# First weight quarters on ScalarE's queue, and the next weight columns split in smaller steps around x tile 2

## The chip, the cores and the metric

The kernel runs on 8 cores of one Trainium2 chip. Each core computes 128 of the 1024 tokens of the output. The metric is the device time of the slowest core in microseconds. Three runs of the kernel before gave a median of 465.26 us, from 465.03 to 465.67. Every core has its own TensorE (matrix products), VectorE, ScalarE, GpSimd and SyncE. DMAs are issued here from SyncE's queue and, for a few of them, from ScalarE's.

## The reference

One layer of a hybrid decoder. Its first step is what matters here: a root mean square norm of x, then one projection to all the head groups' inputs.

```python
def rms_norm(x, w):
    xf = x.astype(jnp.float32)
    y = xf * lax.rsqrt(jnp.mean(xf * xf, axis=-1, keepdims=True) + EPS)
    return (y * w.astype(jnp.float32)).astype(x.dtype)
...
        h = rms_norm(x, ln_mix[l])
        (fq, fk, fv, ff, sz, sxbc, sdt, gq, gk, gv, ga, gr, hq, hf, hi, hg) = split_columns(h @ w_in[l], IN_SPLITS)
        ...
        x = x + mixed @ w_out[l]
        x = x + memory_cross_attention(rms_norm(x, ln_xattn[l]), mem_n, xa_wq[l], xa_wkv[l],
                                       xa_wo[l], xa_qn[l], xa_kn[l])
        x = x + conv_glu_ffn(rms_norm(x, ln_ffn[l]), ffn_w_up[l], ffn_conv_w[l], ffn_conv_b[l], ffn_w_down[l])
```

x is 1024 tokens by 1024 features. The mixers need keys, values and states of all earlier tokens, so each core projects all 1024 tokens for these, and its own 128 tokens for the rest.

## The kernel before

**The products.** x comes transposed, as 8 tiles of 128 features by 1024 tokens, called x tile 0 to 7 here. A weight tile ("item") is 128 output features wide; its 1024 columns are 8 blocks of 128, one for each x tile. A product in near full precision is made of three fast ones: x and w are each split in a rounded part (`x_hi`, `w_hi`) and a remainder (`x_lo`, `w_lo`), and TensorE adds hi by hi, hi by lo and lo by hi.

**The start.** While x arrives, TensorE works on items 1 and 2 together: step k (k from 0 to 7) multiplies x tile k with both items, two halves of 512 tokens each, 12 matmuls in all, and a "small" item with 32 columns by an unsplit product of 4 instructions (`small_part`). Step k needs columns 128k to 128k+128 of the two items. Then comes the sum over features of the squares of x by a product with ones (L2035), and items 3 to 8 one after another, whose weights GpSimd splits.

**Who prepares.** For each x tile ScalarE makes `x_hi` (L1683), which also applies the norm's gain, and later the square (L1693). VectorE makes `x_lo` (L1801) and sums the squares (L1814, `x_sum`). The two engines also split items 1 and 2 (`w_hi` L1687, `w_lo` L1807): columns 0 to 255 first, which serve steps 0 and 1, and the remaining 768 right behind x tiles 1 and 2. All of this runs in an order that is written out by hand on each engine, and the engines tell each other through counting semaphores.

**The ring.** Loads land in a ring of 6 slots. x tiles 0, 1, 2 are in slots 0, 3, 4; items 1 and 2 in slots 1 and 2; the small weights in slot 5. x tiles 3 to 7 follow in slots 0 to 4, and the next item in slot 5. SyncE issues the loads in the order of one list and waits before each until its slot is free (`freed`): a slot that held an x tile is free when the small product, the remainder and the square of it are done; a slot that held item 1 or 2 when the last part of that item is split (`w_split`). So x tile 3 waits for x tile 0, x tile 4 for item 1, x tile 5 for item 2, x tile 6 for x tile 1, x tile 7 for x tile 2. A wait holds all the DMAs behind it in the list.

**What follows the start.** When the sum of squares is done, ScalarE makes the inverse root, VectorE clears the first results out of PSUM, and TensorE runs on with items 3 to 8, the core's own projections, the mixers and the rest of the layer.

Of the kernel before, what the change touches and what calls it, by code (L numbers as in the profile page):

```python
# [26 lines left out]
T = 1024  # L27
KT = D // P
# [36 lines left out]
EARLY, EARLY_AT = 4, 4  # L65
# [4 lines left out]
NI, NW = len(ITEMS), len(OWNED)  # L70
# [9 lines left out]
R_O = R_KV_LATE + KV_LATE  # L80
R_UP = R_O + KT
# [14 lines left out]
def ring_of_val(i):  # L96
    return R_UP + 2 * i + 1


def ring_of_item(n):  # L100

    return (5, 1, 2)[n] if n < 3 else KT + n


def ring_of_x(k):
    return (0, 3, 4)[k] if k < 3 else k + 3
# [52 lines left out]
def build_program(nc):  # L159
    dram = lambda n, s: nc.dram_tensor(n, s, F32, kind="ExternalInput").ap()  # L160
    place_d = dram("place", (P, P))
    xT, xown, wall = dram("xT", (KT, P, T)), dram("xown", (P, KT, NX)), dram("wall", (R_END - KT, P, T))
# [4 lines left out]
    with ExitStack() as ctx:  # L167
# [3 lines left out]
        def E(name):  # L171
            if name not in sems:
                sems[name] = ctx.enter_context(nc.semaphore(name))
            return sems[name]
# [20 lines left out]
        RING = sb("ring", [P, SLOTS, T])  # L195
# [122 lines left out]

        def w_split(w):

            return (E("w_lo"), (3, 4, 5)[w]) if w < 3 else (E("w_split"), w - 2)


        TGROUPS = [(s, t0, t1) for s in ("f0", "f1", "gk", "b", "x0", "x1") for t0, t1 in ((0, 4), (4, NPT))]
# [789 lines left out]
        def down_split(f):  # L1114

            return (E("down_mm"), f + 1) if f < DOWN_PLAIN else (E("down_lo"), f - DOWN_PLAIN + 1)
# [8 lines left out]
        def pe_tail(pe, split_matmuls, kv):  # L1125
# [106 lines left out]
            def val(j):  # L1232

                if j == 0:
                    pe.wait_ge(E("x_lo"), KT + 2)
                elif j == 1:
                    pe.wait_ge(E("x2_rs"), 2)
                else:
                    pe.wait_ge(E("v_out"), 3 * KT + j - 1)
                width = OWN * GROUPS[j][2]  # L1240
                each = T // width
                for q in range(KT // each):
                    i = 4 * j + q
                    pe.wait_ge(E("w_lo"), 5 + i + 1)
                    hi, lo = val_weights(i)
                    for c in range(each):
                        k, cols = each * q + c, slice(width * c, width * c + width)
                        mm = split_matmuls(val_bank(j)[:, 0:width], HXH[:, k, :], HXL[:, k, :], hi[:, cols], lo[:, cols], k == 0, k == KT - 1)
                    mm.then_inc(E("v_mm"), 1)
# [24 lines left out]
            for f in range(NF):  # L1274
# [10 lines left out]
                for h in range(2):  # L1285
                    c = slice(512 * h, 512 * h + 512)
# [137 lines left out]
        def dve_tail(dve, link):  # L1424
# [54 lines left out]
            dve.wait_ge(E("x_hi"), KT + 2)  # L1479
            dve.tensor_tensor(HXL[:], HX[:, :, HALO:NO], HXH[:].bitcast(F32), ALU.subtract).then_inc(E("x_lo"), 1)  # L1480
            for i in range(2):
                dve.wait_ge(E("w_hi"), 4 + i + 1)
                dve.tensor_tensor(val_weights(i)[1], slot(ring_of_val(i)), val_weights(i)[0].bitcast(F32), ALU.subtract).then_inc(E("w_lo"), 1)
            dve.wait_ge(E("x2_rs"), 2)

# [8 lines left out]

            def val_lo(i):

                dve.wait_ge(E("w_hi"), 4 + i + 1)
                hi, lo = val_weights(i)
                dve.tensor_tensor(lo, slot(ring_of_val(i)), hi.bitcast(F32), ALU.subtract).then_inc(E("w_lo"), 1)

# [86 lines left out]
        @block.sync  # L1587
        def _(sp):
            x_tiles = [ring_of_x(k) for k in range(KT)]

            def weight_tile(i):

                return (None, 1, 2, None, None, 0)[i] if i < 6 else i - KT

            def freed(i):

                if i in x_tiles:
                    sp.wait_ge(E("sm_mm"), x_tiles.index(i) + 1)
                    sp.wait_ge(E("x_lo"), x_tiles.index(i) + 2)
                    sp.wait_ge(E("x_sq"), x_tiles.index(i) + 1)  # L1600
                elif i < R_OWN:
                    sp.wait_ge(*w_split(weight_tile(i)))
                elif i < R_V:
                    sp.wait_ge(E("w_used"), i - R_OWN + 1)
                elif i < R_MEM:
                    sp.wait_ge(*w_split(W_V + i - R_V))
                elif i < R_KV:
                    sp.wait_ge(E("m_lo"), KT // 2 * (i - R_MEM + 1))
                    sp.wait_ge(E("m_sq"), i - R_MEM + 1)
                elif i < R_OUT:  # L1610
                    sp.wait_ge(*w_split(W_KV + i - R_KV))
                elif R_KV_LATE <= i < R_O:
                    sp.wait_ge(*w_split(W_KV + N_KV + i - R_O))
                elif i < R_UP:
                    sp.wait_ge(E("w_used"), NW + i - R_OUT + 1 - (KV_LATE if i >= R_O else 0))
                elif i < R_DOWN:
                    f, value = divmod(i - R_UP, 2)
                    sp.wait_ge(*((E("w_lo"), 5 + f + 1) if value else (E("w_used"), NW + 3 * KT + f + 1)))
                else:
                    sp.wait_ge(*down_split(i - R_DOWN))  # L1620

            sp.dma_start(RING[:, 0, 0:512], xT[0][:, 0:512]).then_inc(E("first_x"), 16)
            sp.dma_start(RING[:, 1:3, 0:256], wall[1:3].rearrange("n p c -> p n c")[:, :, 0:256]).then_inc(E("first_w"), 16)
            for i in (0, 5, 3, 1, 2, 4, *range(6, R_O + EARLY_AT), *range(R_UP, R_UP + EARLY), *range(R_O + EARLY_AT, R_O + 6),
                      *range(R_UP + EARLY, R_UP + MORE_SLOTS), R_O + 6, R_O + 7, *range(R_UP + MORE_SLOTS, R_END)):
                s, _, before = place(i)
                if before is None:

                    sp.wait_ge(*((E("y_mm"), 3) if i < R_UP + EARLY else (E("o_mm"), KT)))
                elif before >= 0:  # L1630
                    freed(before)
                src = xT[x_tiles.index(i)] if i in x_tiles else wall[weight_tile(i)]
                c0, c1 = {0: (512, T), 1: (256, T), 2: (256, T), 5: (0, 256)}.get(i, (0, T))
                sp.dma_start(slot(i)[:, c0:c1], src[:, c0:c1]).then_inc(loaded[s], 16)
                if i == x_tiles[-1] + 1:
                    sp.dma_start(PLACE[:], place_d).then_inc(E("inputs"), 16)
                    sp.dma_start(PAR[:, KT:N_PAR], par_d[:, KT:N_PAR]).then_inc(E("inputs"), 16)
                    sp.dma_start(XR[:], xown).then_inc(E("inputs"), 16)
                    sp.dma_start(CON[:], const_d).then_inc(E("inputs"), 16)
                    sp.dma_start(S[0:64, 2, :], valid_d).then_inc(E("inputs"), 16)  # L1640
            tail_stores(sp)

        def got(eng, i):
            s, times, _ = place(i)
            eng.wait_ge(loaded[s], 16 * (times + 1))
# [26 lines left out]
        def _(act):  # L1672
# [12 lines left out]
            def w_hi(n, c):  # L1685

                act.activation(WH[:, n % 2, c], slot(ring_of_item(n))[:, c], ACT.Copy).then_inc(E("w_hi"), 1)  # L1687
# [5 lines left out]
                act.activation(square_at(k), slot(ring_of_x(k)), ACT.Square).then_inc(E("x_sq"), 1)  # L1693

            act.dma_start(PAR[:, 0:KT], par_d[:, 0:KT]).then_inc(E("params"), 16)
            act.preload_act_table_set(LN_EXP)
            act.wait_ge(E("params"), 16)
            act.wait_ge(E("first_x"), 16)
# [6 lines left out]
            for k in range(1, KT):  # L1705
                got(act, ring_of_x(k))
                x_hi(k, slice(0, T))
                if k < 3:
                    got(act, ring_of_item(k))
                    w_hi(k, slice(256, T))  # L1710
                x_square(k - 1)
            x_square(KT - 1)

# [75 lines left out]
        def _(dve):  # L1789
# [14 lines left out]
            def w_lo(n, c, count):  # L1804

                dve.wait_ge(E("w_hi"), count)
                dve.tensor_tensor(WL[:, n % 2, c], slot(ring_of_item(n))[:, c], WH[:, n % 2, c].bitcast(F32), ALU.subtract).then_inc(E("w_lo"), 1)  # L1807
# [23 lines left out]
               .then_inc(E("w_lo"), 1)  # L1831
            for k in range(1, KT):
                x_lo(k, slice(0, T))
                if k < 3:
                    w_lo(k, slice(256, T), 2 + k)
                if k >= 3:
                    x_sum(k - 2)
            x_sum(KT - 2)
# [134 lines left out]
        def _(pe):  # L1973
# [41 lines left out]
            for k in range(KT):  # L2015
                if k:
                    small_part(k)
                for n in (1, 2):
                    if k == 0:
                        pe.wait_ge(E("w_lo"), n)  # L2020
                        for h in range(2):
                            pe.wait_ge(E("x_lo"), 1 + h)
                            item_part(n, k, (h,))
                        continue
                    if k == 2:
                        pe.wait_ge(E("w_lo"), 3 + n)
                    pe.wait_ge(E("x_lo"), k + 2)
                    item_part(n, k)
                if k == 0:
                    small_part(k)  # L2030
# [22 lines left out]
            for m in range(NW):  # L2053
# [3 lines left out]
                lead, n = (0, NX) if OWNED[m] == "c" else (LEAD, NO)  # L2057
# [128 lines left out]
```

## Time and profile before

| | us |
|---|---|
| median of 3 runs | 465.26 (465.03 to 465.67) |
| profiled execution, time | 465.0 |
| its span on the slowest core (core 4) | 463.1 |
| spans of the 8 cores | 461.3 to 463.1 |
| TensorE busy | 449.3 (97%) |
| VectorE busy | 281.8 (61%) |
| ScalarE busy | 184.1 (40%) |
| GpSimd busy | 109.1 (24%) |

The span runs from the first to the last instruction of a core. A busy share says how much of it an engine works; the times at which an engine stands idle, and for what, are in its timeline. In a row of a timeline the first number is the start in us from the span's start, the second the duration, and the square bracket at the end, where there is one, holds the idle time ahead of the instruction and what ended it.

### The profile page before, as it was taken

How to read it: one execution, taken by the hardware profiler on the slowest of the kernel's cores; microseconds unless marked ns; L12 is line 12 of the kernel's file. 1: busy time of each engine (PE TensorE's matmuls, PEld its weight loads, DVE VectorE, ACT ScalarE, POOL GpSimd, SP SyncE). 2: the span in 40 equal slices, each digit the busy share in tenths (PEclk: the TensorE clock that was granted, in tenths of full speed). 3: DMA queues.
4: the chain of work that ended last, by engine and by line, in shares of the span. 5: the costliest groups of instructions: out<-in, count | busy, mean ns of one | idle time of the engine just before them, and what ended most of it. 6: DMA issues, size and time to landing. Idle time of an engine off the chain costs nothing.

```text
span 463.1 us, 7880 instructions; the slowest of 8 cores (461.3 to 463.1 us)
## 1 busy us (share of the span) xinstructions
PE 449.3 (97%) x3256; PEld 390.3 (84%) x3256; DVE 281.8 (61%) x458; ACT 184.1 (40%) x314; POOL 109.1 (24%) x82
## 2 busy tenths in 40 slices
PE   2999999999999999999999999999999999999996
PEld 2667688888989999999988778998799999999685
DVE  2595599988146210186884962444535777887684
ACT  3762345322204322258113033242415555554672
POOL 0036014310061323334266850203411000000000
PEclk9999999999999999999999999999999999999999
DMA  7798101110893111143114331989759999999871
GB/s 185 203 272 311 49 1 47 45 45 4 264 270 100 47 47 45 47 138 89 39 58 137 92 95 44 266 264 260 255 166 315 312 337 320 329 321 319 245 246 47
DMA packets 22163, 77.30 MB, mean 167 GB/s; under 512 B 2606, under 2 KB 3248, under 8 KB 22128
## 3 DMA queue, kind: packets, MB, share of 16 engines
q1 hardware_dynamic: 21952, 76.79, 54.1%
q8 instruction: 26, 0.43, 0.4%
q14 instruction: 9, 0.07, 0.0%
q10 hardware_dynamic: 144, 0.00, 0.0%
q0 software_dynamic: 32, 0.00, 0.0%
HBM read 76.26 MB, written 0.52 MB: 166 GB/s over the span
## 4 chain that ended last, share of the span: by engine, by line
PE 91%; DVE 4%; DMA 3%; issue 1%; ACT 1%; SPq 0%; DVEq 0%; ACTq 0%
PE psum L1976 18%; PE psum L1977 17%; PE psum L1978 17%; PE psum L1134 9%; PE psum L1229 9%; PE psum L2059 5%; DMA ring<-xT 3%; PE psum L1191 1%; PE psum L1281 1%; DVE key_max L1025 1%; PE psum L625 1%; PE psum L1148 1%; PE psum L1212 1%; PE psum L434 1%; PE psum L667 1%
## 5 line engine op out<-in xcount | busy, mean ns | idle before, releaser
L1663 POOL TENSOR_SCALAR w_hi<-ring 128x1024 fp32r<-128x1024 f32 x28 | 31.3, 1117 | 199.3 <-PE psum L1978 114.2
L1665 POOL TENSOR_TENSOR w_lo<-ring,w_hi 128x1024 fp32r<-128x1024 f32 x28 | 70.4, 2514 | 2.3
L1976 PE MATMUL psum<-x_hi,w_hi 128*128 128x512 f32 x128 | 53.2, 416 | 8.5 <-DVE w_lo L1807 6.4
L1976 PE MATMUL psum<-w_hi,x_hi 128*128 128x256 f32 x192 | 54.2, 282 | 0.0
L1977 PE MATMUL psum<-w_lo,x_hi 128*128 128x256 f32 x192 | 53.6, 279 | 0.0
L1978 PE MATMUL psum<-w_hi,x_lo 128*128 128x256 f32 x192 | 53.6, 279 | 0.0
L1977 PE MATMUL psum<-x_lo,w_hi 128*128 128x512 f32 x128 | 51.4, 402 | 0.0
L1978 PE MATMUL psum<-x_hi,w_lo 128*128 128x512 f32 x128 | 51.3, 401 | 0.0
L1976 PEld LDWEIGHTS psum<-x_hi,w_hi 128*128 128x128 f32 x128 | 24.5, 192 | 18.9 <-DVE w_lo L1807 6.3
L1976 PEld LDWEIGHTS psum<-w_hi,x_hi 128*128 128x128 f32 x192 | 36.1, 188 | 0.3 <-issue 0.2
L1977 PEld LDWEIGHTS psum<-w_lo,x_hi 128*128 128x128 f32 x192 | 36.1, 188 | 0.3 <-issue 0.2
L1978 PEld LDWEIGHTS psum<-w_hi,x_lo 128*128 128x128 f32 x192 | 36.1, 188 | 0.0
L1978 PEld LDWEIGHTS psum<-x_hi,w_lo 128*128 128x128 f32 x128 | 24.6, 192 | 6.0
L1977 PEld LDWEIGHTS psum<-x_lo,w_hi 128*128 128x128 f32 x128 | 24.6, 192 | 5.6 <-issue 0.2
L414 DVE SCALAR_TENSOR_TENSOR mem_lo<-ring,params,mem_hi 128x256 fp32r<-128x256 f32 x8 | 5.8, 797 | 30.6 <-ACT mem_hi L341 30.6
L1229 PE MATMUL psum<-gained,more_ring 128*128 128x130 f32 x192 | 22.8, 274 | 0.0
L1229 PEld LDWEIGHTS psum<-gained,more_ring 128*128 128x128 f32 x192 | 22.3, 190 | 0.3
L2059 PE MATMUL psum<-x_gain,ring 128*128 128x130 f32 (+1 forms) x192 | 21.8, 275 | 0.0
L2059 PEld LDWEIGHTS psum<-x_gain,ring 128*128 128x128 f32 x192 | 21.7, 190 | 0.1
L1976 PE MATMUL psum<-mem_hi,w_hi 128*128 128x256 f32 x64 | 19.3, 302 | 0.0
L1229 PE MATMUL psum<-gained,ring 128*128 128x130 f32 x160 | 19.2, 274 | 0.0
L1229 PEld LDWEIGHTS psum<-gained,ring 128*128 128x128 f32 x160 | 18.7, 190 | 0.2
(377 smaller groups left out, 1003.8 us busy)
## 6 DMA issues: line engine op xcount, KB each, us to landing
ring<-wall SPq DMA_DIRECT2D x96, 512.0 KB, 6.3
more_ring<-wall SPq DMA_DIRECT2D x36, 512.0 KB, 8.5
ring<-xT SPq DMA_DIRECT2D x7, 512.0 KB, 6.2
ring<-wall SPq DMA_DIRECT2D x2, 384.0 KB, 9.6
const<-consts SPq DMA_DIRECT2D x1, 646.5 KB, 10.1
x_own<-xown SPq DMA_DIRECT2D x1, 532.0 KB, 8.3
ring<-xT SPq DMA_DIRECT2D x2, 256.0 KB, 4.6
out<-out_sb SPq DMA_DIRECT2D x2, 256.0 KB, 2.2
```

The source lines that it names most:

```text
L414: dve.scalar_tensor_tensor(MTL[:, k, :], quad(slot(R_MEM + j))[:, c, :], par(P_MEM, k), MTH[:, k, :].bitcast(F32), ALU.mult, ALU.subtract)\
L434: mm = pe.matmul(PS[4 + j], B64, KSQ[:, j // 2, 512 * (j % 2):512 * (j % 2) + 512], start=True, stop=True)
L625: mm = pe.matmul(score_bank(i, hh)[:, at:at + NO], K[r, p, P * t:P * t + P], ow(f"fq{p}")[r, :], start=True, stop=True)
L667: mm = pe.matmul(PS[2][:, 32 * i:32 * i + 32], HKN[:, f, n, :], HQX[:, f, n, :, :], start=True, stop=True)
L1134: mm = pe.matmul(tail_bank(n)[:, 0:NO], weights(ring + n)[:, k, :], rhs(k), start=i == 0, stop=i == KT - 1)
L1229: mm = pe.matmul(gate_bank(f), weights(ring_of_gate(f))[:, k, :], HX[:, k, :], start=k == 0, stop=k == KT - 1)
L1663: pool.tensor_scalar(hi, slot(ring), 1.0, 1.0, ALU.mult, ALU.mult).then_inc(E("w_rounded"), 1)
L1665: pool.tensor_tensor(lo, slot(ring), hi.bitcast(F32), ALU.subtract).then_inc(E("w_split"), 1)
L1976: pe.matmul(out, hi_w, hi_x, start=first, stop=False, **form)
L1977: pe.matmul(out, hi_w, lo_x, start=False, stop=False, **form)
L1978: return pe.matmul(out, lo_w, hi_x, start=False, stop=last, **form)
L2059: mm = pe.matmul(own_bank(m)[:, 0:n], weights(R_OWN + m)[:, k, :], XO[:, k, lead:NX], start=k == 0, stop=k == KT - 1)
```

## The change

Three things are changed in the start.

- The DMA of the first 256 columns of items 1 and 2 is issued by ScalarE, behind its DMA of the norm's gains, and no longer by SyncE.
- The remaining 768 columns are loaded in two steps. Columns 256 to 511 of both items come by one DMA (semaphore `next_w`) ahead of x tile 2, and columns 512 to 1023 by one DMA each behind x tile 2.
- They are split in smaller steps too. Columns 256 to 511 of both items are split behind x tile 1, columns 512 to 1023 of item 1 behind x tile 2, and those of item 2 behind x tile 3. `w_lo` and `w_hi` count two more, so every later wait on them has its number raised by 2. TensorE waits for splits ahead of steps 2 and 4, where it waited ahead of step 2 alone.

```diff
@@ w_split
-            return (E("w_lo"), (3, 4, 5)[w]) if w < 3 else (E("w_split"), w - 2)
+            return (E("w_lo"), (3, 6, 7)[w]) if w < 3 else (E("w_split"), w - 2)
@@ SyncE
             sp.dma_start(RING[:, 0, 0:512], xT[0][:, 0:512]).then_inc(E("first_x"), 16)
-            sp.dma_start(RING[:, 1:3, 0:256], wall[1:3].rearrange("n p c -> p n c")[:, :, 0:256]).then_inc(E("first_w"), 16)
-            for i in (0, 5, 3, 1, 2, 4, *range(6, R_O + EARLY_AT), *range(R_UP, R_UP + EARLY), *range(R_O + EARLY_AT, R_O + 6),
+            for i in (0, 5, 3, 4, 1, 2, *range(6, R_O + EARLY_AT), *range(R_UP, R_UP + EARLY), *range(R_O + EARLY_AT, R_O + 6),
...
+                if i == 4:
+                    sp.dma_start(RING[:, 1:3, 256:512], wall[1:3].rearrange("n p c -> p n c")[:, :, 256:512]).then_inc(E("next_w"), 16)
                 src = xT[x_tiles.index(i)] if i in x_tiles else wall[weight_tile(i)]
-                c0, c1 = {0: (512, T), 1: (256, T), 2: (256, T), 5: (0, 256)}.get(i, (0, T))
+                c0, c1 = {0: (512, T), 1: (512, T), 2: (512, T), 5: (0, 256)}.get(i, (0, T))
@@ ScalarE
             act.dma_start(PAR[:, 0:KT], par_d[:, 0:KT]).then_inc(E("params"), 16)
+            act.dma_start(RING[:, 1:3, 0:256], wall[1:3].rearrange("n p c -> p n c")[:, :, 0:256]).then_inc(E("first_w"), 16)
...
-                if k < 3:
-                    got(act, ring_of_item(k))
-                    w_hi(k, slice(256, T))
+                if k == 1:
+                    act.wait_ge(E("next_w"), 16)
+                    w_hi(1, slice(256, 512))
+                    w_hi(2, slice(256, 512))
+                elif k < 4:
+                    got(act, ring_of_item(k - 1))
+                    w_hi(k - 1, slice(512, T))
@@ VectorE
-                if k < 3:
-                    w_lo(k, slice(256, T), 2 + k)
+                if k == 1:
+                    w_lo(1, slice(256, 512), 3)
+                    w_lo(2, slice(256, 512), 4)
+                elif k < 4:
+                    w_lo(k - 1, slice(512, T), 3 + k)
@@ TensorE
-                    if k == 2:
-                        pe.wait_ge(E("w_lo"), 3 + n)
+                    if k == 2 or k == 4:
+                        pe.wait_ge(E("w_lo"), 1 + k + n)
```

SyncE's queue at the start of the program, before (`ring<-xT` is an x tile or half of it, `ring<-wall` a weight load):

```order
L1622 DMA ring<-xT 128x512
L1623 DMA ring<-wall 128x2x256
L1634 DMA ring<-xT 128x512
L1634 DMA ring<-wall 128x256
L1634 DMA ring<-xT 128x1024
L1634 DMA ring<-wall 128x768 x2
L1634 DMA ring<-xT 128x1024 x6
```

And in the changed kernel:

```order
L1622 DMA ring<-xT 128x512
L1635 DMA ring<-xT 128x512
L1635 DMA ring<-wall 128x256
L1635 DMA ring<-xT 128x1024
L1632 DMA ring<-wall 128x2x256
L1635 DMA ring<-xT 128x1024
L1635 DMA ring<-wall 128x512 x2
L1635 DMA ring<-xT 128x1024 x5
```

The quarters have left the second place, and x tile 2, which was the first of the six x tiles in a row, stands ahead of both last weight loads.

VectorE's work from the remainder of x tile 1 on, before (`w_lo` are splits of items 1 and 2, `scratch` the sum of squares):

```order
L1801 SCALAR_TENSOR_TENSOR x_lo<-ring,params,x_hi 128x1024
L1807 TENSOR_TENSOR w_lo<-ring,w_hi 128x768
L1801 SCALAR_TENSOR_TENSOR x_lo<-ring,params,x_hi 128x1024
L1807 TENSOR_TENSOR w_lo<-ring,w_hi 128x768
L1801 SCALAR_TENSOR_TENSOR x_lo<-ring,params,x_hi 128x1024
L1814 TENSOR_TENSOR scratch<-fgk 128x1024
L1801 SCALAR_TENSOR_TENSOR x_lo<-ring,params,x_hi 128x1024
```

And in the changed kernel:

```order
L1807 SCALAR_TENSOR_TENSOR x_lo<-ring,params,x_hi 128x1024
L1813 TENSOR_TENSOR w_lo<-ring,w_hi 128x256 x2
L1807 SCALAR_TENSOR_TENSOR x_lo<-ring,params,x_hi 128x1024
L1813 TENSOR_TENSOR w_lo<-ring,w_hi 128x512
L1807 SCALAR_TENSOR_TENSOR x_lo<-ring,params,x_hi 128x1024
L1813 TENSOR_TENSOR w_lo<-ring,w_hi 128x512
L1820 TENSOR_TENSOR scratch<-fgk 128x1024
L1807 SCALAR_TENSOR_TENSOR x_lo<-ring,params,x_hi 128x1024
```

The last split now stands behind the remainder of x tile 3; before, both items were split when x tile 2 was done. ScalarE's order moved in the same way.

## Rows read from the trace of the kernel before

**Rows 1.** The page's head: span of the slowest core.

```profile
span 463.1 us, 7880 instructions; the slowest of 8 cores (461.3 to 463.1 us)
```

**Rows 2.** The list of cores, with the granted clock of TensorE.

```profile
core 0: 462.7 us, clock 0.998
...
core 4: 463.1 us, clock 1.000
...
core 7: 462.7 us, clock 1.000
```

**Rows 3.** Timeline of TensorE, core 4: start, duration, line, tiles, shape, idle time before.

```profile
9.79 0.79 PE L1976 MATMUL psum<-x_hi,w_hi 128*128 128x512 f32 x1 [1.79 <-DVE x_lo L1801]
...
13.61 1.07 PE L1996 MATMUL psum<-ring,small_w 128*32 128x256 f32 x16
...
22.18 0.50 PE L1976 MATMUL psum<-x_hi,w_hi 128*128 128x512 f32 x1 [0.37 <-DVE x_lo L1801]
...
29.31 0.50 PE L1976 MATMUL psum<-x_hi,w_hi 128*128 128x512 f32 x1
...
39.35 1.88 PE L2035 MATMUL psum<-scratch,ones 128*128 128x512 f32 x4
```

**Rows 4.** Timeline of ScalarE, core 4: roundings of x tiles 0, 3, 5.

```profile
8.23 0.72 ACT L1683 ACTIVATE x_hi<-ring,params 128x512 fp32r<-128x512 f32 x1 [2.39 <-DMA ring<-xT]
...
19.66 1.15 ACT L1683 ACTIVATE x_hi<-ring,params 128x1024 fp32r<-128x1024 f32 x1 [1.80 <-DMA ring<-xT]
...
24.02 1.16 ACT L1683 ACTIVATE x_hi<-ring,params 128x1024 fp32r<-128x1024 f32 x1 [0.28 <-DMA ring<-xT]
```

**Rows 5.** Timeline of VectorE, core 4: two splits, x tiles 3 and 5, last sums.

```profile
5.87 0.42 DVE L1807 TENSOR_TENSOR w_lo<-ring,w_hi 128x256 fp32r<-128x256 f32 x1 [0.73 <-ACT w_hi L1687]
...
17.41 0.95 DVE L1807 TENSOR_TENSOR w_lo<-ring,w_hi 128x768 fp32r<-128x768 f32 x1
20.84 1.28 DVE L1801 SCALAR_TENSOR_TENSOR x_lo<-ring,params,x_hi 128x1024 fp32r<-128x1024 f32 x1 [2.48 <-ACT x_hi L1683]
...
25.51 1.28 DVE L1801 SCALAR_TENSOR_TENSOR x_lo<-ring,params,x_hi 128x1024 fp32r<-128x1024 f32 x1
...
31.39 6.73 DVE L1814 TENSOR_TENSOR scratch<-scratch,fgk 128x1024 f32<-128x1024 f32 x3
```

**Rows 6.** Timeline of SyncE's queue, core 4: issues of x tiles 0 (second half), 3, 5.

```profile
1.64 0.46 SPq L1634 DMA_DIRECT2D ring<-xT  x1
...
14.31 0.33 SPq L1634 DMA_DIRECT2D ring<-xT  x1
...
18.39 0.33 SPq L1634 DMA_DIRECT2D ring<-xT  x1
```

**Rows 7.** Issue to landing, x tiles 3 and 4, cores 0 to 7 in turn.

```profile
DMA to landing us min/median/max: 4.4/4.8/5.3
...
DMA to landing us min/median/max: 3.4/3.8/4.3
...
DMA to landing us min/median/max: 3.5/4.0/4.4
...
DMA to landing us min/median/max: 4.2/4.7/5.2
...
DMA to landing us min/median/max: 5.3/5.8/6.2
...
DMA to landing us min/median/max: 4.0/5.0/6.1
...
DMA to landing us min/median/max: 3.3/4.4/5.4
...
DMA to landing us min/median/max: 5.1/5.5/6.0
```

**Rows 8.** Timelines of VectorE and TensorE, core 7: remainder of x tile 3, sum of squares.

```profile
20.07 1.28 DVE L1801 SCALAR_TENSOR_TENSOR x_lo<-ring,params,x_hi 128x1024 fp32r<-128x1024 f32 x1 [2.33 <-ACT x_hi L1683]
...
38.58 1.88 PE L2035 MATMUL psum<-scratch,ones 128*128 128x512 f32 x4
```

More of the change, by code:

```diff
@@ L1243, in val @@
                     i = 4 * j + q
-                    pe.wait_ge(E("w_lo"), 5 + i + 1)
+                    pe.wait_ge(E("w_lo"), 7 + i + 1)
                     hi, lo = val_weights(i)
@@ L1481, in dve_tail @@
             for i in range(2):
-                dve.wait_ge(E("w_hi"), 4 + i + 1)
+                dve.wait_ge(E("w_hi"), 6 + i + 1)
                 dve.tensor_tensor(val_weights(i)[1], slot(ring_of_val(i)), val_weights(i)[0].bitcast(F32), ALU.subtract).then_inc(E("w_lo"), 1)
@@ L1495, in val_lo @@
             def val_lo(i):
-                dve.wait_ge(E("w_hi"), 4 + i + 1)
+                dve.wait_ge(E("w_hi"), 6 + i + 1)
                 hi, lo = val_weights(i)
@@ L1617, in freed @@
                     f, value = divmod(i - R_UP, 2)
-                    sp.wait_ge(*((E("w_lo"), 5 + f + 1) if value else (E("w_used"), NW + 3 * KT + f + 1)))
+                    sp.wait_ge(*((E("w_lo"), 7 + f + 1) if value else (E("w_used"), NW + 3 * KT + f + 1)))
                 else:
```

## The prediction

> **What bounds the kernel now.** Read the head of the page first: the span of the slowest core is 463.1 us [rows 1], and the program took 465.0 us, so 1.9 us lie around the span. TensorE works in nearly all of the span, so a gain can only come from a stretch in which it waits. The list of cores comes next: core 4 is the slowest with 463.1 us, cores 0 and 7 have 462.7 [rows 2]; whatever shortens core 4 alone stops paying after 0.4 us. Then the timeline of TensorE on core 4 [rows 3], where the reader is to see four things. Its work of step 0 has a hole until 9.79 us; step 0 is done with the small product at 13.61; step 3 begins at 22.18 after 0.37 us of idle time; and from there TensorE runs without a wait through step 5 (29.31) to the sum of squares (L2035) at 39.35. After that nothing depends on the loads of the start, so the remaining 423.8 us are a constant that is shifted as a whole.
>
> Who is late in the start is in the timelines of ScalarE and VectorE [rows 4, 5]. ScalarE gets the second half of x tile 0 at 8.23, rounds it, VectorE makes the remainder, TensorE goes on at 9.79: that transfer bounds step 0. x tile 3 lands at 19.66, its remainder starts at 20.84, and TensorE waits for that at 22.18. x tile 5 lands at 24.02, again just ahead of an idle ScalarE; its remainder starts at 25.51, long before step 5 needs it. Last, VectorE's sums of squares end at 31.39 + 6.73 = 38.12, and TensorE wants the total at 39.35. So 1.23 us of slack on core 4 is all that separates VectorE's chain from TensorE's.
>
> That chain is fed by a loop. SyncE may load x tile 3 only when slot 0 is free, at 14.31, when TensorE's small product of step 0 is over [rows 6]; x tiles 4 and 5 go into the slots of items 1 and 2 and wait for the remainders of those two tiles (w_lo). Tile 5 was issued at 18.39, when the 768 last columns of item 2 had been split.
>
> **The change, part by part.**
>
> *The first quarters on ScalarE's queue.* SyncE issues one DMA less ahead of the second half of x tile 0, which went out at 1.64 [rows 6] and now goes at 1.17: 0.47 us sooner. Its landing at 8.23 is 6.6 us after its issue, and 768 KB have to come in by then in either order. The transfers bound it, not the issue. ScalarE issues at 1.17, where SyncE issued the same quarters. The extra issue on ScalarE delays only the table load, covered by the wait for its first data. Bounds: a gain of the whole 0.47 us, or a loss of the same size if the quarters now take turns with x. I take 0. The Trainium skill ("DMA: Bandwidth & Descriptors", section "Issuing engines are not separate DMA queues") says that such a split saves the time of the issue alone, since all queues feed the same 16 engines; by that rule the gain could not be over 0.47, and the sum would be that much lower at best.
>
> *Next quarters and x tile 2 ahead of the halves.* x tile 2 had 2688 KB of loads up to its end, now 2176 KB, so it lands up to 2 us earlier. On core 4 nothing waited for it: step 2 needed no wait. Two splits of 768 columns become two of 256 and two of 512, two instructions more on each of ScalarE and VectorE. VectorE's 256 columns took 0.42 us and 768 took 0.95 [rows 5], so 512 lie between, at 0.68. In the wait for x tile 3 (VectorE was idle 2.48 us ahead of 20.84) the extra ones cost nothing.
>
> *The last half of item 2 behind x tile 3.* This is the part that I think decides. The split of its last 512 columns stands after x tile 3's on both engines, and x tile 5 goes into its slot. So x tile 5 can no longer be issued before x tile 3 has landed and been split. Step by step on core 4:
> - x tile 3 is issued and lands as before: remainder starts at 20.84 and takes 1.28: 22.1.
> - The split of 512 columns takes 0.68, less about 0.1 by which neighbours overlap on this engine: 22.7. ScalarE's part of it, rounding 512 columns right behind x tile 3's, lies under VectorE's remainder.
> - x tile 5 is issued at 22.7, not 18.39: 4.3 us later. x tiles 6 and 7 and everything behind them stand after it in SyncE's queue and go out later too, in one burst.
> - From issue to landing, x tile 3, which also met an empty queue, took 4.4, 3.4, 3.5, 4.2, 5.3, 4.0, 3.3 and 5.1 us on the eight cores [rows 7]; the first number of each row. The median is 4.1. x tile 5 lands at 26.8, not 24.02.
> - Between landing and the start of the remainder lie 1.18 us (19.66 to 20.84): 28.0, not 25.51. It ends at 29.2; step 5 on TensorE starts at 29.31. Just hidden.
> - From the start of that remainder to the end of the sums VectorE took 38.12 - 25.51 = 12.6 us without idle time, the last three sums with 6.73 us in it. The new chain ends at 28.0 + 12.6 = 40.6. TensorE wants it at 39.35: a wait of 1.3 us where there was none.
>
> So of the 2.5 us by which that remainder is late, 1.2 were slack and 1.3 reach TensorE. Bounds from rows 7: with a landing of 3.3 us, as the best core had, the wait is 0.5; with 5.3, as the worst had, step 5 waits too and the loss is 2.5. GpSimd's next split is released when TensorE is through step 7, at about 39.3, and can get in ahead of the last sum: the three sums with 6.73 us in rows 5 show that these engines hold each other up, and I put one more microsecond at most on that.
>
> *Issue of x tile 4* waits for the first 512-column split behind x tile 2, so it goes out some 1.6 us later. Behind tile 3 it took up to 6.2 us to land (the third number of a row in [rows 7]); alone it takes some 4 and is here by 21, while step 4 starts midway between 22.18 and 29.31. In exchange x tile 3 has the DMA engines to itself. That may shorten its landing, of which 5.3 us on core 4 is the worst of eight: 0 to 1 us. I take 0.2, which also removes half of the wait of 0.37 at step 3.
>
> *The sum.* Core 4: 463.1 + 1.3 - 0.2 = 464.2 of span. Core 7, the same way: its remainder of x tile 3 starts at 20.07 [rows 8], issue of tile 5 at 21.9, landing 26.0, remainder 27.2, end 39.8, TensorE ready at 38.58: 1.2 later, 463.9. So the slowest core gives 464.2, with 1.9 around it 466.1 against its own 465.0, +1.1. That execution was 0.26 us faster than the median of the runs, 465.26. Added to the median it is 466.4. I say 466.3.
>
> **The rivals.**
>
> *Hidden (no change).* If landings shorten to the best that rows 7 show, since fewer transfers are in flight, x tile 3 takes 4.3 on core 4 and x tile 5 takes 3.3: issue 21.7, landing 25.0, end 26.2 + 12.6 = 38.8, before TensorE comes (38.98, as the 0.37 is gone too). Then only the 0.37 is won, cores 0 and 7 lead, 464.6 by the profile, 464.9 by the median. For it: four cores have landings of 4.0 or less. Against: the slowest core sets the time, and it is enough that one of eight has two long landings.
>
> *Taking turns (slower still).* The first quarters no longer stand behind the first half of x tile 0 but beside it. If they land only with the second half, at 8.2, ScalarE rounds them first, then the x half, and TensorE has the first half's three products left to do: its second group comes 0.8 us after 9.79. With the late chain this is 467.1. The Trainium skill, same page, section "Queues, rings and completion order", says that each DMA engine alternates between its queues packet by packet, which would do just this; no row here shows two large transfers on two queues.
>
> *Faster.* The mechanism is the second half of x tile 0: with 256 KB less ahead of it in its own queue it lands at about 6.9, not 8.23, and closes 1.3 of the 1.79 us of TensorE's hole ahead of 9.79. Core 4 starts 1.3 us sooner, all loads behind move up with it, and the chain at L2035 is late by no more than that. It wins if the half lands over 1 us sooner on the slow cores and the loop is hidden as in the first rival: 464.0. Against it: the same 768 KB must come, and cores 0 and 7 do not start at 9.79, so they lead after 0.4 us.
>
> **How the numbers follow.** Late sums of squares, the forecast: 0.46, with 465.7 to 467.0 as its own range. Hidden: 0.28. Taking turns: 0.13. Faster: 0.13. About 0.2% (0.93 us) is what a measurement of this kernel can tell from no change: under 464.33 is faster, over 466.19 slower. Of the forecast's 0.46 a quarter, 0.11, lies below 466.19; with the 0.28 of the hidden case that makes 0.39 for the same. The other 0.35 and the turns' 0.13 make 0.48 for slower, and faster is 0.13. The range must reach the hidden case below and the turns above: 464.5 to 467.4.
>
> **What would show it.** SyncE's issue of x tile 5 between 20 and 23 us on all cores, at the heels of a 512-column remainder; x tile 5's landing near 26 to 27 on core 4; VectorE idle for about 2 us before that tile's remainder; and in TensorE's waits a new row, the sum of squares (its line in the new kernel is some lines lower) waiting for the sums on VectorE, 0.5 to 2 us on most cores. If that row is missing, the forecast's step is wrong. If TensorE's step 0 starts over 0.5 us away from 9.79 and the small product from 13.61, the first part was valued wrong. The forecast falls if landings of x tile 5 are near 3.3 us everywhere, or if the start moves by over 1 us on the slowest cores.

## The result, and the profile after

The changed kernel is slower. Its median is 467.25 us, that of the kernel before in the same measurement 465.12 us; the ratio is 1.0044, with a 95% interval of 1.0029 to 1.0059. That is 2.1 us, where the forecast was 466.3, about 1 us more than before. The profiled execution took 467.23 us. One execution of the six, in which the cores of one die ran at a lower clock, is left out of the ratio, as such executions are in all the ratios below.

The list of cores of the changed kernel, to be read beside [rows 2]:

```profile
core 0: 460.7 us, clock 1.000
core 1: 463.1 us, clock 0.999
core 2: 461.8 us, clock 0.998
core 3: 464.8 us, clock 1.000
core 4: 462.1 us, clock 0.998
core 5: 463.8 us, clock 0.999
core 6: 465.1 us, clock 0.998
core 7: 461.9 us, clock 1.000
```

The cores have moved apart. Before, all lay between 461.3 and 463.1 us. Now the fastest has 460.7, and the slowest, which alone sets the time, 465.1. Of each pair of neighbours (0 and 1, 2 and 3, 4 and 5, 6 and 7) one is at 462.1 or below, and the other at 463.1 or above.

What TensorE waited for in the first 60 us, core 6 (total us, times, longest):

```profile
PE psum L1985 <- DVE w_lo L1813: 8.8, 1, 8.8
PE psum L2044 <- DVE scratch L1820: 1.4, 1, 1.4
PE psum L1985 <- DVE x_lo L1807: 0.9, 1, 0.9
```

The first row is the wait for the first weights, at the start. The second row did not exist before: L2044 is the sum of squares (L2035 before), and it waits 1.4 us for VectorE's sums. Cores 1, 3 and 5 show the same row with 1.1, 1.3 and 1.0 us; cores 0, 2, 4 and 7 do not have it. The third row is step 5, which waits 0.9 us for the remainder of x tile 5; before, it did not wait on core 4.

The timelines of core 6 show the loop. SyncE's queue, issues of x tiles 3 and 5 (answer to [rows 6]):

```profile
14.25 0.33 SPq L1635 DMA_DIRECT2D ring<-xT  x1
...
21.35 0.33 SPq L1635 DMA_DIRECT2D ring<-xT  x1
```

VectorE, core 6, with start, duration, tiles and idle time before (answer to [rows 5]):

```profile
19.43 1.28 DVE L1807 SCALAR_TENSOR_TENSOR x_lo<-ring,params,x_hi 128x1024 fp32r<-128x1024 f32 x1 [2.51 <-ACT x_hi L1684]
20.63 0.69 DVE L1813 TENSOR_TENSOR w_lo<-ring,w_hi 128x512 fp32r<-128x512 f32 x1
...
28.43 1.28 DVE L1807 SCALAR_TENSOR_TENSOR x_lo<-ring,params,x_hi 128x1024 fp32r<-128x1024 f32 x1 [3.65 <-ACT x_hi L1684]
...
34.53 6.73 DVE L1820 TENSOR_TENSOR scratch<-scratch,fgk 128x1024 f32<-128x1024 f32 x3
```

ScalarE, core 6 (answer to [rows 4]): the first quarter of item 1 (columns 0 to 255), the second half of x tile 0, and x tile 5:

```profile
7.85 0.42 ACT L1688 ACTIVATE w_hi<-ring 128x256 fp32r<-128x256 f32 x1 [2.29 <-DMA ring<-wall]
8.18 0.71 ACT L1684 ACTIVATE x_hi<-ring,params 128x512 fp32r<-128x512 f32 x1
...
27.25 1.15 ACT L1684 ACTIVATE x_hi<-ring,params 128x1024 fp32r<-128x1024 f32 x1 [4.06 <-DMA ring<-xT]
```

TensorE, core 6 (answer to [rows 3]):

```profile
13.55 1.07 PE L2005 MATMUL psum<-ring,small_w 128*32 128x256 f32 x16
...
29.77 0.50 PE L1985 MATMUL psum<-x_hi,w_hi 128*128 128x512 f32 x1 [0.89 <-DVE x_lo L1807]
...
41.41 1.95 PE L2044 MATMUL psum<-scratch,ones 128*128 128x512 f32 x4 [1.44 <-DVE scratch L1820]
```

Read them in the order of time. The remainder of x tile 3 starts at 19.43; the split of item 2's last half follows and ends at 21.32; SyncE issues x tile 5 at 21.35. It is rounded at 27.25, and VectorE, which has stood idle for 3.65 us, makes its remainder at 28.43. TensorE's step 5 is 0.89 us late by then. VectorE's chain ends at 34.53 + 6.73 = 41.26, TensorE goes on at 41.41. The small product of step 0 at 13.55 is where it was on core 4 before (13.61), so of the 2.0 us between the two slowest cores nothing was lost up to there. This compares the slowest core with the slowest: core 6 itself had that product at 12.45 before, and over the cores it came at 12.40 to 13.80 before and at 11.77 to 13.56 now.

The span ended 465.1 - 41.41 = 423.7 us after the sum of squares, as on core 4 before (423.8). Nothing behind the start has changed.

### The profile page after: what moved, and what is told of

The parts are those of the page before. It is cut to its first block, busy times and chain, and to the rows that moved or that the text cites. A ratio compares the mean times of both kernels' runs of the same rounds, so it can differ in the third digit from the quotient of the medians.

```text
span 464.8 us, 7887 instructions; the slowest of 8 cores (460.7 to 465.1 us)
## 1 busy us (share of the span) xinstructions
PE 449.6 (97%) x3256; PEld 390.5 (84%) x3256; DVE 282.5 (61%) x460; ACT 184.2 (40%) x316; POOL 107.9 (23%) x82
## 4 chain that ended last, share of the span: by engine, by line
PE 87%; DVE 6%; DMA 3%; issue 2%; ACT 1%; ACTq 0%; DVEq 0%
PE psum L1985 17%; PE psum L1986 16%; PE psum L1987 16%; PE psum L1134 8%; PE psum L1229 8%; PE psum L2068 5%; DMA ring<-xT 2%; DVE scratch L1820 2%; PE psum L1191 1%; PE psum L1281 1%; DMA ring<-wall 1%; DVE key_max L1025 1%; PE psum L625 1%; PE psum L1148 1%; PE psum L1212 1%
## 5 line engine op out<-in xcount | busy, mean ns | idle before, releaser
L1807 DVE SCALAR_TENSOR_TENSOR x_lo<-ring,params,x_hi 128x1024 fp32r<-128x1024 f32 (+1 forms) x9 | 11.3, 1251 | 15.3 <-ACT x_hi L1684 15.3
## 6 DMA issues: line engine op xcount, KB each, us to landing
x_own<-xown SPq DMA_DIRECT2D x1, 532.0 KB, 10.3
```

What stands on the lines that cost most here:

```text
L1807: dve.scalar_tensor_tensor(XL[:, k, c], slot(ring_of_x(k))[:, c], par(P_LNM, k), XH[:, k, c].bitcast(F32), ALU.mult, ALU.subtract)\
```

## The experiments

Two theories stood at first. A: the loop through x tile 5's slot costs the time. B: the start does, the first quarters on ScalarE's queue. "The quarters" are columns 0 to 255 of items 1 and 2, and "the x half" is the second half of x tile 0. The first four kernels were run on one chip beside the kernel before (464.72 us there), the second four on another occasion (464.95 us), and the last kernel once, by itself. All differences in us below are against the kernel before of the same occasion, in medians.

### Both last halves split behind x tile 2

```diff
-                elif k < 4:
-                    got(act, ring_of_item(k - 1))
-                    w_hi(k - 1, slice(512, T))
+                elif k == 2:
+                    got(act, ring_of_item(1))
+                    w_hi(1, slice(512, T))
+                    got(act, ring_of_item(2))
+                    w_hi(2, slice(512, T))
```

VectorE's order is changed in the same way.

> The changed kernel, but ScalarE and VectorE split the last halves of both items behind x tile 2, so item 2's is no longer behind x tile 3. Theory A (the loop: x tile 5 waits for item 2's last split, its late landing makes the sums of squares late): x tile 5 is issued at 17 to 18.5 us again, TensorE's wait at the sum of squares is gone on all cores, time 464.6 to 465.4. Theory B (the start costs the time: the first quarters on ScalarE's queue land later): time stays at 466.8 to 467.5, and step 0 ends as late as in the changed kernel.

464.93 us, ratio 1.0005 (0.9997 to 1.0014): the loss is gone, with the first quarters still on ScalarE's queue. x tile 5 was issued at 15.2 to 16.8 us, even sooner than forecast (17 to 18.5), as x tile 2 and the halves are here sooner. No core waited for more than 0.04 us at the sum of squares. A holds. B as the cause of most of the loss falls.

### The quarters' queue alone

```diff
             act.dma_start(PAR[:, 0:KT], par_d[:, 0:KT]).then_inc(E("params"), 16)
+            act.dma_start(RING[:, 1:3, 0:256], wall[1:3].rearrange("n p c -> p n c")[:, :, 0:256]).then_inc(E("first_w"), 16)
```

This is the kernel before, with that DMA taken out of SyncE's queue.

> The kernel before with one edit: the first quarters of items 1 and 2 are issued by ScalarE's queue. Theory A: nothing later depends on it, the time is within 0.5 us of before (464.6 to 465.6); the second half of x tile 0 lands up to 1 us sooner and the quarters up to 1 us later, which cancel. Theory B: 466 to 467.3, as in the changed kernel.

465.27 us, ratio 1.0010 (1.0001 to 1.0019): 0.5 us slower, just clear of nothing and at the edge of what A allows. ScalarE's timeline on core 6 of this kernel shows how:

```profile
3.51 0.72 ACT L1682 ACTIVATE x_hi<-ring,params 128x512 fp32r<-128x512 f32 x1 [0.57 <-DMA params<-par]
7.21 0.42 ACT L1686 ACTIVATE w_hi<-ring 128x256 fp32r<-128x256 f32 x1 [2.98 <-DMA ring<-wall]
7.53 0.71 ACT L1682 ACTIVATE x_hi<-ring,params 128x512 fp32r<-128x512 f32 x1
```

ScalarE stood 2.98 us waiting for the quarters, and when it had rounded them the second half of x was there already: its row has no idle time. Before it was the other way round, 2.39 us of idle time ahead of the x half [rows 4]. On all eight cores, here and in the changed kernel, the quarters land behind the x half. Averaged over the cores of the changed kernel, the x half lands at 6.1 us, where it was 7.6 before, and the quarters at 7.2, where it was 6.1. The two shifts nearly cancel: the small product of step 0 starts at 13.3 us on average in this kernel, at 13.0 in the changed one and at 13.1 before. These are averages of one execution each, so the tenths say little.

### The order and the splits, with the quarters on SyncE

```diff
             sp.dma_start(RING[:, 0, 0:512], xT[0][:, 0:512]).then_inc(E("first_x"), 16)
+            sp.dma_start(RING[:, 1:3, 0:256], wall[1:3].rearrange("n p c -> p n c")[:, :, 0:256]).then_inc(E("first_w"), 16)
...
-            act.dma_start(RING[:, 1:3, 0:256], wall[1:3].rearrange("n p c -> p n c")[:, :, 0:256]).then_inc(E("first_w"), 16)
```

> The changed kernel with one edit taken back: the first quarters are issued by SyncE in second place, as before; order of loads and splits stay changed. Theory A: the loop is still there, x tile 5 is issued at 20 to 22.5 us, TensorE waits 0.5 to 2 us at the sum of squares on about half of the cores, time 466.8 to 467.6. Theory B: back to 465.0 to 465.4.

466.52 us, ratio 1.0041 (1.0029 to 1.0053). The time is 0.3 us under the range of A, and the loss is 1.8 us, about that of the whole change. x tile 5 was issued at 18.5 to 20.8, mostly ahead of the 20 to 22.5 that were forecast; four cores wait for the sums, 0.8 to 1.9 us. B falls for good as the cause of the loss.

### GpSimd's first split behind the sums

```diff
+            pool.wait_ge(E("x_sum"), KT - 1)
             for n in range(3, NI):
                 split(n, ring_of_item(n), n % 2)
```

> The changed kernel, but GpSimd waits with its first split (item 3) until VectorE's last sum of squares is done. It takes away the 3.3 us by which these two engines hold each other up. Theory A says x tile 5 stays late (issued at 20 to 22.5 us) but the last three sums take 3.5 us and not 6.7, the sums end at 38 us on the slowest core, and the wait at the sum of squares goes; item 3's split then ends at 40.5 to 42, so TensorE may wait there by up to 1 us: time 465.3 to 466.5. Theory B: no change, 467.2, or slower.

465.58 us, ratio 1.0018 (1.0007 to 1.0029). x tile 5 is about as late as in the changed kernel (issued at 19.0 to 21.6, there at 20.0 to 21.4), yet over half of the loss is gone. VectorE on core 5, the slowest, and GpSimd there:

```profile
28.39 1.29 DVE L1808 SCALAR_TENSOR_TENSOR x_lo<-ring,params,x_hi 128x1024 fp32r<-128x1024 f32 x1 [3.31 <-ACT x_hi L1685]
...
34.26 3.88 DVE L1821 TENSOR_TENSOR scratch<-scratch,fgk 128x1024 f32<-128x1024 f32 x3
...
38.23 1.05 POOL L1664 TENSOR_SCALAR w_hi<-ring 128x1024 fp32r<-128x1024 f32 x1 [36.96 <-DVE scratch L1821]
```

The remainder of x tile 5 starts at 28.39, as late as on core 6 of the changed kernel, but the last three sums take 3.88 us in place of 6.73, and end at 38.14. GpSimd's rounding takes 1.05 us here. Alone, neither engine is slow; beside each other both take longer. TensorE reaches the sum of squares at 39.77 and does not wait. What is left of the loss is the late step 5 on that core (1.0 us), and on core 2 0.5 us of waiting for GpSimd's split.

### The order of loads alone

This is the kernel with the quarters on SyncE, and with both last halves split behind x tile 2 as in the first experiment.

> The changed kernel with two parts taken back: the first quarters on SyncE in second place, and item 2's last half split behind x tile 2. What is left is the new order of loads with the next quarters. Theory A (only the late split costs): x tile 5 issued at 16.5 to 18.5 us, no wait at the sum of squares. Theory C (the order of loads with quarters on SyncE lets step 0 end sooner, as its small product at 12.2 us on average against 13.1 in the kernel before suggests): 464.0 to 464.5, faster than before by 0.3 to 0.8 us. Rival D (that start was the chance of one execution): 464.5 to 465.1, as before.

465.02 us, ratio 1.0001 (0.9990 to 1.0013). Theory C, that this version is faster than before, falls. The reason is not that the early start was the chance of one execution, as D had it: in this profile too the small product of step 0 comes early on average, at 12.5 us against 13.1 before (12.2 in the third experiment). But on core 3, the slowest, it comes at 14.31, later than on any core before (13.80), and the slowest core sets the time. Whether the start is really sooner, two profiles do not settle. x tile 5 was issued at 15.8 to 16.7, a little sooner than expected. That x tile 2 comes sooner is worth nothing, since nothing waited for it.

### The gate alone

```diff
+                if i == ring_of_x(5):
+                    sp.wait_ge(E("x_lo"), 5)
```

> The version with both last halves split behind x tile 2 and the quarters on ScalarE's queue (464.93 us), plus one wait: SyncE issues x tile 5 only when the remainder of x tile 3 is done. Splits stay early, so this is the late issue alone. Theory A: x tile 5 issued at 19.5 to 22 us, TensorE waits 0.3 to 1.5 us at the sum of squares, time 465.8 to 466.8, the whole loss less the 0.6 us by which the split itself held up the issue and VectorE. Rival E (the place of the split on VectorE and ScalarE costs, not the issue): 464.7 to 465.2.

466.29 us, ratio 1.0031 (1.0019 to 1.0043), where the version without the wait had 1.0005. So some 0.26% or 1.2 us come from the late issue of x tile 5, and of the loads that stand behind it in the queue, by itself, with every split in its early place. The two kernels were measured on different occasions, each ratio is uncertain by 0.1%, and the effect is clear of that. TensorE's waits on the slowest core, core 1:

```profile
PE psum L1990 <- DVE w_lo L1817: 9.1, 1, 9.1
PE psum L2049 <- DVE scratch L1824: 1.3, 1, 1.3
```

The same row as in the changed kernel is back. The other 0.13% (0.6 us) fit the 0.69 us that the split takes on VectorE between x tile 3 and the sums, which both delays the issue and lengthens the chain. That again is the difference of two such ratios, and here it is no larger than their uncertainty: this part is not shown.

### The small product of step 0 between the items

The version with the new order of loads alone, and on TensorE `small_part(0)` ahead of item 2's part of step 0, on ScalarE `x_square(0)` ahead of x tile 1.

> The version of the first of these four (new order of loads, quarters on SyncE, early splits), and TensorE does the small product of step 0 between the two items and ScalarE squares x tile 0 ahead of x tile 1, so that slot 0 is free sooner: x tile 3 issued at 11.5 to 12.5 us, not 13 to 14.5. Theory A: x tile 3 is no bound for the slow core any more (wait at step 3 gone on all cores), 0 to 0.4 us under the version without it: 463.8 to 464.6. Rival: the earlier load competes with x tile 2 and the halves, step 2 waits: 464.5 to 465.5.

465.24 us, ratio 1.0007 (0.9999 to 1.0016). x tile 3 was issued at 10.3 to 11.4 us, over 2 us sooner, and took 4.8 us to land on average where the others had 3.5: it now meets the loads of x tile 2 and of the halves. Nothing is won: in the version without this edit no core waited at step 3, so x tile 3 was no bound there. The time lies in the range of the rival, but its mechanism is not seen either, as no core waits at step 2. The slowest core of the profiled execution does not bear on this: core 6 had no wait in the steps, and spent 426.3 us from the sum of squares to the end, where the other seven spent 423.3 to 424.0. As an attempt to beat the kernel before it failed.

### The changed kernel once more

> The changed kernel itself, beside the others on one chip. Theory A: 466.3 to 467.3, the wait at the sum of squares on about half of the cores, and on those x tile 5 takes over 5 us to land while the other core of the pair has it in under 4.

467.06 us, ratio 1.0044 (1.0029 to 1.0058), the same loss on another occasion: 2.0 us by that ratio. Cores 1, 3, 5 and 7 wait 1.2 to 1.5 us at the sum of squares, and on these x tile 5 took 4.9 to 5.5 us (one of them stayed under the 5 that were expected), on their neighbours 3.2 to 3.6.

### One load at a time

```diff
+                if i == ring_of_x(6):
+                    sp.wait_ge(loaded[place(ring_of_x(5))[0]], 16 * (place(ring_of_x(5))[1] + 1))
```

> The changed kernel, but SyncE issues x tile 6, and all behind it, only when x tile 5 has landed. This is not to be faster; it shows what makes x tile 5 land late on one core of each neighbouring pair (0 and 1, 2 and 3, 4 and 5, 6 and 7): 5.0 to 5.9 us on the core that issues it second, 3.1 to 3.6 on the first. Theory P (the first core's burst of x tiles 5, 6, 7 and the next item takes the bandwidth): with no burst, x tile 5 lands in 3.2 to 4.3 us on all cores. Rival Q (the second core is slow by itself): 5 us and more stay on one core of each pair. Time 467 to 469, as x tile 6 then comes late by about 3 us.

From issue to landing, x tile 5, cores 0, 1, 3 and 5 of the changed kernel (each row is one transfer):

```profile
DMA to landing us min/median/max: 3.1/3.1/3.1
...
DMA to landing us min/median/max: 5.0/5.0/5.0
...
DMA to landing us min/median/max: 5.9/5.9/5.9
...
DMA to landing us min/median/max: 5.6/5.6/5.6
```

Cores 3 and 6 have the same 5.9. And in this kernel, cores 0, 2 and 4:

```profile
DMA to landing us min/median/max: 3.2/3.2/3.2
...
DMA to landing us min/median/max: 3.3/3.3/3.3
...
DMA to landing us min/median/max: 3.8/3.8/3.8
```

Core 1 has 3.2 as well, and cores 3, 5, 6 and 7 have 3.3. So no core is slow by itself: Q falls. The long landings go when neither core of a pair has a burst behind x tile 5. A core's own burst alone does not make them, since the four quick cores of the changed kernel have one too. So P holds as far as the neighbour's burst is the cause. Its mechanism, that the burst takes the bandwidth, is another matter. Here are the DMA engines of the changed kernel's cores 2 and 3 in steps of 1 us from their issue of x tile 5, at 20.09 and 21.12. The last two numbers of a row are the busy share of the core's DMA engines and the GB/s that they moved (the ones before them are of TensorE: its busy time, its instructions and the granted clock). Core 2, second and third step (in its first step they moved nothing):

```profile
21.09:22.09 1.00, 1.00 (x5) 1.00 0.73 233
22.09:23.09 1.00, 1.00 (x6) 1.00 1.05 406
```

Core 3, first to fourth step:

```profile
21.12:22.12 1.00, 1.00 (x11) 1.00 0.00 0
22.12:23.12 1.00, 1.00 (x5) 1.00 0.00 0
23.12:24.12 1.00, 1.00 (x6) 1.00 0.17 61
24.12:25.12 1.00, 1.00 (x9) 1.00 1.02 377
```

The DMA engines of core 3 do not run at a low rate at first, they stand still, and later run at about the rate of core 2. From the issue of x tile 5 to its first packet the four quick cores of the changed kernel took 0.9 to 1.1 us and the four late cores 1.8 to 2.7; from there to landing 2.2 to 2.5 and 3.2 to 3.6. So of the 2.3 us that the late cores have more on average, 1.3 pass before any data moves. With the gate of this kernel all eight need 0.9 to 1.3 us to the first packet. What the two cores share at that point no run shows.

The one execution took 466.99 us, the low end of what was expected; it has no comparison of its own. x tile 6 is late instead: core 1 waits 2.6 us for its sums.

## Why the prediction was right, and where its sizes were off

*The first quarters.* Taken as 0, with 0.47 us either way. Alone they cost 0.5 us (1.0001 to 1.0019), so the value was at the bound; but the first experiment, with the same queue, had no loss clear of nothing (0.9997 to 1.0014), so in the sum for the changed kernel 0 may well stand. The reason was wrong in part: I let the transfers bound the x half in either order. Its landing did move, by 1.5 us to the front, and the quarters' by 1.1 to the back. The rival "taking turns" is nearer to what happened: the quarters were overtaken. It was not quite right either, since it let them land with the x half, and its price of 0.8 was too high for the 0.5 measured; that the early x half gives the rest back is argued, not shown. The Trainium skill says in "DMA: Bandwidth & Descriptors", section "Queues, rings and completion order", that each DMA engine alternates between its queues packet by packet. The trace agrees: on core 6 of the changed kernel, between 5.5 and 6.5 us, 131 packets came over one queue and 210 over the other. The other rule that I cited from the Trainium skill, section "Issuing engines are not separate DMA queues" of the same page, that a second issuer saves issue time alone, does not by itself describe what the rows show: 0.47 us of issue became 1.5 us of landing for one transfer, at the cost of the other.

*The new order of loads.* Taken as 0, and 0 it is (ratio 1.0001).

*The loop.* Right as the mechanism, shown by undoing it (1.0005), by keeping it with the quarters back on SyncE (1.0041) and by putting its gate alone (1.0031 from 1.0005). The split took 0.69 us, forecast 0.68. x tile 5 was issued at 21.35 on the slowest core and at 19.96 to 21.35 over all; the forecast was 20 to 23.

*Its sizes.* The forecast came out at about half of the loss. 467.25 us lies only 0.15 under the upper end of the whole range, which was set for the turns, and above 467.0, the upper end that the late sums had for themselves. On core 6 the terms are these.
- The landing of x tile 5 was mis-sized. I took the median of [rows 7], 4.1 us, for all cores; on core 6 it was 5.9, 1.8 more. It was 3.1 to 3.4 on four cores and 5.0 to 5.9 on the other four, and the slowest core sets the time. The bound from rows 7, 5.3, stood for that case, and gave a loss of 2.5 us with step 5 waiting too. What I had named as an edge of the range was the common case: in all five profiles of kernels with a late issue and a burst behind it, one core of each pair is in that case. [Rows 7] had it already: there each pair has one short landing (3.4, 3.5, 4.0 and 3.3) and one long one (4.4, 4.2, 5.3 and 5.1), and a median of 4.1 lies between the two kinds.
- "Step 5: just hidden" failed: it waited 0.9 us on core 6, 0.7 on core 5 and 0.3 on core 3. This comes out of the same late landing and is no loss of its own, because the end of the sums decides when TensorE goes on; had step 5 not waited, the wait at the sum of squares would have been that much longer.
- The saving at x tile 3 was larger than my 0.2: with the engines to itself it landed in 3.7 us on average, not 4.1, and in 3.4 when the changed kernel ran again. On core 6 it took 3.97, where the sum has 5.3 less 0.2: 1.15 us less.

The chain from the remainder of x tile 5 to the last sum was taken from before as 12.6 us; it took 41.26 - 28.43 = 12.8, 0.2 more, and 0.15 us passed from the last sum to TensorE, which I had at nothing. Together: the forecast had TensorE at the sum of squares at 40.4 (40.6 less 0.2), and 40.4 + 1.8 - 1.15 + 0.2 + 0.15 = 41.4, as measured. So two errors, of 1.8 and 1.15, cancelled in part. That the forecast wait of 1.3 us at the sum of squares was 1.4 on core 6, and 1.0 to 1.4 on four cores, is luck: with step 5, core 6 waited 2.3 us in all. "On most cores" was too many: it was half. GpSimd's next split did not get in ahead of the last sum.

*The rivals.* "Hidden" is what the four cores with short landings show, but they do not set the time. Only one of them, core 0 with 460.7 us, is below all the cores before (461.3 at least); its x tile 3 took 4.4 us, so it has its lead not from there but from its start, as its small product came at 11.77. "Faster" did not happen; the x half did land over 1 us sooner, and ScalarE then waited for the quarters.

## What to carry to other kernels

A load that is moved or a split that is postponed changes more than its own reader. Ask which slot it frees, which load waits for that slot, and what is queued behind that load: here half a weight tile, split some 3 us later (x tile 5 was issued at 20.6 us on average, and at 17.7 before), moved three x tiles into one late burst. When eight cores run the same program and the slowest one counts, put in the sum the long landing of the spread and not its median, and look whether the spread is of two kinds. A chain with 1.2 us of slack on the engine beside the critical one is nearly critical.

## What the runs showed of the hardware

Two neighbouring cores disturb each other's bursts. There are five profiles with a late issue and a burst behind it (the changed kernel twice, the quarters on SyncE, GpSimd's split delayed, the gate alone), with 20 pairs. In every one the core that issued x tile 5 first had it in 3.1 to 3.8 us, and its neighbour, 0.5 to 2.8 us later, in 4.9 to 5.9. Which came first is read from each core's own span start; that the spans of a pair start together is assumed. Without the burst all eight took 3.2 to 3.8. The Trainium skill says in "HBM Reference", section "Specifications (TRN2)", that the two cores of a domain share its bandwidth. The trace can agree with that for the smaller part of the delay, the time from the first packet to landing (2.2 to 2.8 us on the first cores of the 20 pairs, 2.5 to 3.6 on the second). The larger part comes before it: the first packet moves 0.9 to 1.1 us after the issue on the first core, and 1.8 to 2.7 us after it on the second, whose DMA engines stand still until then. That is a wait, and not a slower transfer.

VectorE's sums and GpSimd's split hold each other up: three sums took 6.73 us beside the split and 3.88 without it, and GpSimd's rounding 2.05 and 1.05 us. In the changed kernel this was worth over half of the loss (1.0044 against 1.0018), though both engines look idle for much of the start.
